# Four slots of rounded weights, spaced 4128 bytes apart instead of 4096

### What does this kernel compute?

```python
for layer in range(DEPTH):                                   # DEPTH = 2
    h = h + 0.5 * swiglu(rmsnorm(h, ffn_norm[layer, 0]), ffn_w_gu[layer, 0], ffn_w_down[layer, 0])
    hn = rmsnorm(h, mix_norm[layer])
    if layer < N_A_LAYERS:
        h = h + rg_lru_block(hn, ...)                        # gated recurrence over the sequence
    else:
        h = h + swa_sink_attention(hn, k_band, v_band, valid, ...)
    h = h + 0.5 * swiglu(rmsnorm(h, ffn_norm[layer, 1]), ffn_w_gu[layer, 1], ffn_w_down[layer, 1])
    if layer == N_A_LAYERS - 1:
        k_band, v_band, valid = shared_kv(h, kv_norm, w_kv, pos)
return rmsnorm(h, final_norm)
```

### What does the change do?

The spacing of the slots in `w_hi` grows by 8 floats (32 bytes), so that `w_lo` and what lies behind it move by 128 bytes. The ring of raw places, which lies over the same bytes, is divided into two tensors to follow the same layout: `raw_hi` with the padded spacing, `raw_lo` without. A load of two blocks into a pair of places is described with three dimensions (partition, block, column) for these places.

```diff
+HI_PAD = 8
...
-VIEWS = (27184, 29704)
+VIEWS = (27216, 29704)
...
-            w_hi = sb("w_hi", [P, RING, BLK], F32R, where=part)
+            w_hi = sb("w_hi", [P, RING, BLK + HI_PAD], F32R, where=part)
             w_lo = sb("w_lo", [P, RING, BLK], F32R, where=part)
...
-            raw_ring = sb("raw_ring", [P, 2 * RING, BLK], where=part)
+            raw_hi = sb("raw_hi", [P, RING, BLK + HI_PAD], where=part)
+            raw_lo = sb("raw_lo", [P, RING, BLK], where=part)
...
-            sb("before_heads", [P, 27 * BLK], where=part)
+            sb("before_heads", [P, 27 * BLK + RING * HI_PAD], where=part)
...
-                return raw_ring[:, int(name[-1]) + n * RING, :]
+                return (raw_lo if n else raw_hi)[:, int(name[-1]), 0:BLK]
...
             if name.startswith("slot"):
-                name, n = "ring", int(name[-1]) + n * RING
+                slot = int(name[-1])
+                return (raw_lo if n else raw_hi)[:, slot:slot + 2, 0:BLK]
...
-            return w_hi[:, n, :], w_lo[:, n, :]
+            return w_hi[:, n, 0:BLK], w_lo[:, n, :]
...
-                sp.dma_start(raw_two(b), weights[b:b + 2, :, :].rearrange("n p c -> (n p c)")
-                             .rearrange("(p c) -> p c", p=P)).then_inc(raw_loaded[PLACE[b]], 16)
+                two = weights[b:b + 2, :, :].rearrange("n p c -> (n p c)")
+                if PLACE[b][0].startswith("slot"):
+                    two = two.rearrange("(p a c) -> p a c", p=P, a=2)
+                else:
+                    two = two.rearrange("(p c) -> p c", p=P)
+                sp.dma_start(raw_two(b), two).then_inc(raw_loaded[PLACE[b]], 16)
```

More of the change, by code:

```diff
@@ L307, in trunk_program @@
         with ExitStack() as part:
-            sb("before_band_heads", [P, 27 * BLK], where=part)
+            sb("before_band_heads", [P, 27 * BLK + RING * HI_PAD], where=part)
             band_heads = sb("band_heads", [P, HEADS_KEPT, BLK], F32R, where=part)
@@ L367, in raw_two @@
             if name.startswith("slot"):
-                name, n = "ring", int(name[-1]) + n * RING
-            of = {"early": raw_early, "ring": raw_ring, "hg": raw_hg, "act": raw_act, "more": raw_more,
+                slot = int(name[-1])
+                return (raw_lo if n else raw_hi)[:, slot:slot + 2, 0:BLK]
+            of = {"early": raw_early, "hg": raw_hg, "act": raw_act, "more": raw_more,
                   "head": raw_head}[name]
@@ L525, in band_rest @@
             elif name.startswith("slot"):
-                at = address["raw_ring"] + (int(name[-1]) + n * RING) * BLK
+                at = address["raw_lo"] + int(name[-1]) * BLK if n else address["raw_hi"] + int(name[-1]) * (BLK + HI_PAD)
             elif name == "third":
```

### Where does the old version spend its time?

How to read it: one execution, slowest core, us unless ns; L and a number is a source line. 1 busy time by engine, 2 the same in 40 slices (tenths; PEclk the granted TensorE clock), 3 DMA queues, 4 the chain that set the end, 5 groups by cost and what they waited for, 6 DMA issues and landing times.

```text
span 775.4 us, 8224 instructions; the slowest of 8 cores (769.0 to 775.4 us)
## 1 busy us (share of the span) xinstructions
PE 749.8 (97%) x3246; PEld 511.7 (66%) x3246; DVE 318.0 (41%) x430; ACT 256.6 (33%) x346; POOL 174.9 (23%) x84
## 2 busy tenths in 40 slices
PE   7999999999999999999999999899999999999865
PEld 6888788888888888888886446678543344633322
DVE  4756212443311333343678967888013112321101
ACT  5634222323212232334523984787000001410001
POOL 0153454445443544444421000000001000000000
PEclk9999999999999999999999999999999999999997
DMA  8994342332323230001695999899999999999991
GB/s 247 318 331 140 111 136 82 108 109 82 109 82 109 88 102 28 1 0 55 198 325 208 290 310 288 277 332 339 332 338 334 342 338 341 329 335 342 338 332 43
DMA packets 35653, 165.76 MB, mean 214 GB/s; under 512 B 4896, under 2 KB 5280, under 8 KB 25248
## 3 DMA queue, kind: packets, MB, share of 16 engines
q1 hardware_dynamic: 34368, 163.99, 64.0%
q10 hardware_dynamic: 1248, 1.25, 0.6%
HBM read 164.96 MB, written 0.26 MB: 213 GB/s over the span
## 4 chain that ended last, share of the span: by engine, by line
PE 88%; DMA 6%; DVE 3%; ACT 1%; issue 1%; SPq 0%; DVEq 0%; ACTq 0%
PE bank L1479 17%; PE bank L1480 17%; PE bank L1481 17%; PE bank L1540 10%; PE bank L1565 8%; PE bank L1552 5%; DMA raw_act<-weights_dram 5%; PE bank L1579 4%; PE bank L1615 4%; DMA raw_early<-weights_dram 2%; PE bank L1583 2%; DVE rounded_view L1232 1%; PE bank L1653 1%; PE bank L1655 1%; PE bank L1630 1%
## 5 line engine op out<-in xcount | busy, mean ns | idle before, releaser
L1479 PE MATMUL bank<-hg_hi,w_hi 128*128 128x512 f32 x416 | 162.9, 392 | 2.8 <-DVE w_lo L518 1.3
L1481 PE MATMUL bank<-hg_hi,w_lo 128*128 128x512 f32 x416 | 161.9, 389 | 0.0
L1480 PE MATMUL bank<-hg_lo,w_hi 128*128 128x512 f32 x416 | 161.9, 389 | 0.0
L518 POOL TENSOR_TENSOR w_lo<-raw_early,w_hi 128x1024 fp32r<-128x1024 f32 x30 | 74.0, 2467 | 132.2 <-ACT w_hi L669 132.2
L1479 PEld LDWEIGHTS bank<-hg_hi,w_hi 128*128 128x128 f32 x416 | 78.1, 188 | 21.0 <-DVE hg_lo L1016 2.0
L518 POOL TENSOR_TENSOR w_lo<-raw_first,w_hi 128x1024 fp32r<-128x1024 f32 (+1 forms) x30 | 69.7, 2326 | 87.3 <-ACT w_hi L669 87.3
L1481 PEld LDWEIGHTS bank<-hg_hi,w_lo 128*128 128x128 f32 x416 | 78.1, 188 | 16.3
L1480 PEld LDWEIGHTS bank<-hg_lo,w_hi 128*128 128x128 f32 x416 | 78.1, 188 | 16.0 <-issue 0.2
L1028 DVE TENSOR_TENSOR tmp<-bank,norms 128x512 f32<-128x512 f32 x44 | 30.2, 691 | 113.8 <-PE bank L1481 113.7
L1479 PE MATMUL bank<-act_hi,w_hi 128*128 128x512 f32 x176 | 68.6, 390 | 0.4 <-DVE act_lo L1099 0.4
L1481 PE MATMUL bank<-act_hi,w_lo 128*128 128x512 f32 x176 | 68.5, 389 | 0.0
(11 more groups left out here) (254 smaller groups left out, 995.4 us busy)
## 6 DMA issues: line engine op xcount, KB each, us to landing
raw_early<-weights_dram SPq DMA_DIRECT2D x64, 512.0 KB, 14.3
raw_hg<-weights_dram SPq DMA_DIRECT2D x20, 1024.0 KB, 14.8
raw_act<-weights_dram SPq DMA_DIRECT2D x20, 1024.0 KB, 17.6
raw_ring<-weights_dram SPq DMA_DIRECT2D x15, 1024.0 KB, 16.5
raw_first<-weights_dram SPq DMA_DIRECT2D x22, 512.0 KB, 3.3
raw_early<-weights_dram SPq DMA_DIRECT2D x10, 1024.0 KB, 15.9
raw_more<-weights_dram SPq DMA_DIRECT2D x17, 512.0 KB, 10.0
h<-weights_dram SPq DMA_DIRECT2D x8, 1024.0 KB, 18.5
```

Source lines behind the costliest of these rows:

```text
L518: unit.tensor_tensor(lo[:, cols], raw(b)[:, cols], hi[:, cols].bitcast(F32), ALU.subtract).then_inc(done, 1)
L1479: nc.tensor.matmul(dst, hi, x_hi[:, k, :], start=(k == 0), stop=False)
L1480: nc.tensor.matmul(dst, hi, x_lo[:, k, :], start=False, stop=False)
L1481: mm = nc.tensor.matmul(dst, lo, x_hi[:, k, :], start=False, stop=(k == k_tiles - 1))
```

### How long did it take before?

| | |
|---|---|
| time, median of 3 runs | 775.48 us (lowest 775.41) |
| profiled execution, span of the slowest core | 775.4 us |
| spans of the 8 cores | 769.0 to 775.4 us |
| TensorE matmuls busy | 749.8 us (97%) |
| VectorE, ScalarE, GpSimd busy | 318.0, 256.6, 174.9 us |
| chain that ended last | PE 88%, DMA 6%, DVE 3%, ACT 1% |
| read from HBM | 164.96 MB, 213 GB/s over the span |

### What did the forecast say?

TensorE's matmuls bound the kernel up to about 400 us, then the weight stream sets the end. 775.5 + 0 (TensorE) + about 0.5 (stream) = 776.0 us, range 773.7 to 779.

### What happened to the run time?

Run time went up by 1.1%.

The kernel takes 783.04 us (median of 4 runs) against 775.48 us: a ratio of 1.0111, with a 95% interval of 1.0099 to 1.0122. The two medians lie 7.6 us apart; the ratio on record, which is not their plain quotient, makes it 8.6 us (7.7 to 9.5). Runs in which the cores of a die had a clearly lower granted clock are left out of every time and ratio here (832.80 and 877.38 us of the kernel before, and three of eleven with the split loads alone). The spans of the cores in the profiled run lie between 774.9 and 780.6 us.

The account below looks back on a forecast made before the run.

Parts of the forecast that it names:

- TensorE's term: Split stage, up to about 400 us: 592 matmuls with a head stay at 389 ns, 0 us of change.
- collisions between slots: Split stage: they would show as a spread of matmul durations; none worth a tenth of a microsecond per block.
- the sum: Whole kernel: 775.5 + 0 (TensorE) + about 0.5 (stream) = 776.0 us.
- the spacing itself removes nothing: Slots of rounded heads: moving them apart removes nothing that the prediction could price.
- split loads cost 0 to 1.6 us, about 0.5: 15 loads into the raw ring: pieces of 4 KB, up to 1,920 packets more, at most 3.5% more time.
- 592 matmuls with a head: Split stage: the count of matmuls taken to stay at 389 ns, giving 0 us of change.
- the weights stream at 330 to 340 GB/s: From about 400 us: the rate of the weight loads, with the chain of waits ending on a DMA.
- the stream sets the end: From about 400 us: all of the split loads' cost, 0 to 1.6 us, would reach the end.
- the strongest way to a slower kernel: 15 ring loads a third longer, 46 to 62 us: 791 us, slower by 2%; chance of over 2% slower 0.03.

### Why was the prediction wrong?

The time of 783.04 us lies above the range of 773.7 to 779 us, though within 2% of the 775.48 us of before. The main cause of the measured outcome is that TensorE's matmuls of the split stage (the first 420 us, where every weight is used as a rounded head and a rest) start every 231.7 ns instead of every 226.8 ns, since the heads of the weights and the inputs no longer lie at a distance of a multiple of 512 bytes. 1776 matmuls x 4.9 ns are 8.7 us, and the kernel became 8.6 us slower by the ratio of 1.0111 (interval 1.0099 to 1.0122), 7.6 us by the medians. Moving everything behind the heads by 128 bytes, at the old spacing and with unsplit loads, gave 233.3 ns and 786.52 us (ratio 1.0156); moving the inputs alone gave 232.4 ns and 785.19 us (1.0139); moving heads, rests and inputs together gave 226.8 ns and 774.94 us (1.0000).

Point by point:

- **That matmuls of the split stage keep their 389 ns, so that TensorE's term is 0 us: wrong, and this is the step that failed.** The prediction looked for collisions between slots, that is between TensorE and the engines that fill the other slots, found no spread in the durations (387 to 402 ns) and took the same 389 ns for the kernel after. But in this stage of the kernel before, every pair of a stationary and a moving tile was at the same distance modulo 512 bytes, namely 0. A row taken at one distance says nothing of another. The diff moved the inputs by 128 bytes and the heads by 0 to 96, and this second half of the change was never priced on TensorE. What it measured is 4.9 ns in each of 1776 matmuls, 8.7 us where the sum has 0.
- **A clue lay in the profile before.** Matmuls of the same shape and type, behind the split stage, were slower. By line, before the change (busy us, mean ns of one):

```profile
L1480 PE MATMUL bank<-act_lo,w_hi 128*128 128x512 f32 x176 | 68.5, 389 | 0.0
L1579 PE MATMUL bank<-rounded_view 128*128 128x512 f32 x80 | 31.5, 394 | 0.0
L1583 PE MATMUL bank<-band_heads,rounded_view 128*128 128x512 f32 x80 | 25.1, 394 | 0.0
```

  394 ns without idle time in front, where the split stage had 389. There the inputs are the stationary operand and lie in `tmp`, another region. By the sizes of the buffers in the kernel, the heads of the weights (`band_heads`) lie 192 bytes from them modulo 512, and so do some of the rests, while other rests lie at a distance of 0. The start times on core 0 before the change agree with distance as the reason. In blocks whose rests are 192 bytes off, the products start every 233.1 to 233.4 ns; where they are at 0, the products with rests start every 229.5 ns. In the four kernels that moved `band_heads` by 128 bytes more (320 off), line 1583 starts every 230.3 to 231.4 ns instead of 233.1. No run changed this distance alone, but the two durations side by side would have asked the question.
- **That the spacing itself removes nothing: borne out as far as it was tried.** With the old spacing and the same 128 bytes behind the heads the kernel was slower (786.52 us) than with the new spacing (783.04 us). In the changed kernel the slots differ, 229.2 ns where the heads are 64 bytes short of the inputs' offset and 233.2 ns where they are 128 short. The new spacing without any offset of the inputs was not tried, so a gain or loss of the spacing itself is not told apart.
- **That split loads cost 0 to 1.6 us, about 0.5: inside its range, in part by luck.** Only 5 of the 15 loads were split, with 640 packets more instead of up to 1,920, and by themselves they took the kernel from 774.83 to 775.82 us (ratio 1.0016, which is 1.2 us, interval 0.4 to 2.0). So by the middle of the interval a third of the packets cost about twice what all were given.
- **Two readings were loose and changed nothing.** The prediction counted 592 matmuls with a head; the stage has 592 of each of three products, so 1184 use a head of the weights and 1776 are in the stage. And the weights stream at 330 to 340 GB/s only from about 500 us: from 407 to 504 us the page before has 208 to 310 GB/s.
- **That the stream sets the end, so that what delays it reaches the end: right, and it held for nearly all of TensorE's delay too.** The last chain ends on a wait of 32 us for DMA, and yet it absorbed little. The start distances give 8.7 us for the change, 11.5 us (6.5 ns x 1776) with all behind the heads moved and 9.9 us (5.6 ns x 1776) with the inputs alone moved; by the medians against 774.83 us the kernels took 8.2, 11.7 and 10.4 us longer. Within the profiled executions, up to 1 to 2 us of the change's delay may be lost there. From 380 to 400 us the rate on core 0 was 316 GB/s before and 198 GB/s after, because loads wait for places that TensorE frees.
- **That the strongest way to a slower kernel was a third more time for the split loads, 791 us: slower came true, the mechanism did not.** The late slices of the stream kept their rate, and the split loads by themselves cost 1.2 us.

The rates also bear on a sentence of the Trainium skill, page "TensorE: Matmul & The Clock Gate", section "Step-by-step: what each phase is for": TensorE has two read ports of SBUF, and loading the next tile's weights does not take bandwidth from the running matmul. The weight loads kept their 188 ns here, but a loss that follows the distance between the two operands, 233.3 ns against 226.8 ns, is hard to fit with full independence of the two reads for float32r tiles. The measurement decides on the rate. Whether the two reads meet at all, or the loss arises elsewhere, no run here shows; the product with the rests, whose own two operands kept their distance of 0, slowed as well (397 ns against 389 with all behind the heads moved).

### What carries over to other kernels?

When a change moves a buffer that TensorE reads, work out the distance between the stationary and the moving tile before and after, for every pair of operands, and look for matmuls of the same shape at other distances in the trace: a constant duration at one distance proves nothing for another. Here multiples of 512 bytes were the fast case for float32r tiles of 128 and 512 columns, and 128 bytes off cost 6.5 ns in 226.8. A matmul can be slowed by the offset of its neighbours in the sequence, as the products with the rests were. Gaps for any purpose are then best put where they move both operands together. Compare start to start, or the number of matmuls in a fixed stretch: 5 ns in one matmul look like nothing, 15 matmuls fewer in 150 us do not. And where a load waits for a place that a slow stage frees, a wait for DMA at the end is little or no slack for that stage.

### What was not expected of the hardware?

- 128 bytes between the offsets of two operands of the same engine cost 2.9% of TensorE's rate (226.8 to 233.3 ns from start to start) at the full granted clock, while moving both by 128 bytes cost nothing.
- The loss follows a pattern by address, which shows in the averages over the rounds through a slot: with heads 64 bytes short of the inputs' offset the three products started after 232, 227 and 226 ns for even tiles and 229, 231 and 229 ns for odd ones; at 128 bytes short, after 233, 232 and 235 ns for all. Nor does the loss grow evenly with the distance: on average it was 233.1 ns at 32 bytes short, 229.2 at 64, 231.1 at 96 and 233.2 at 128.
- With the inputs alone moved, so that rests are off too, the mean was 232.4 ns, a little less than the 233.3 ns with only the heads off: the loss does not grow with the number of products that are off.
- In the profiled run after the change, two cores had a lower clock in the tail. Their rows:

```profile
core 4: 780.5 us, clock 0.977
core 5: 780.6 us, clock 0.977
```

  This is not what made the kernel slower: one of its four runs had no core below a clock of 0.995, and took 782.69 us.
